# A two-layer hybrid decoder on eight cores: order of loads, forget chain by tile, and finer side work beside attention

**Trace summary.** How to read it: one execution, slowest core, us unless ns; L and a number is a source line. 1 busy time by engine, 2 the same in 40 slices (tenths; PEclk the granted TensorE clock), 3 DMA queues, 4 the chain that set the end, 5 groups by cost and what they waited for, 6 DMA issues and landing times.

```text
span 2629.8 us, 37299 instructions; the slowest of 8 cores (2619.2 to 2629.8 us)
## 1 busy us (share of the span) xinstructions
PE 2365.3 (90%) x13658; PEld 1178.6 (45%) x13888; DVE 1170.1 (44%) x1806; ACT 955.3 (36%) x1385; POOL 196.7 (7%) x217
## 2 busy tenths in 40 slices
PE   0668888999999999999996889899999999999997
PEld 0235555444444444444443555444454444444443
DVE  1532366444344553434464226753443545443345
ACT  0245667323253421120233556743224343112023
POOL 2200000111110100000020000011101000000000
PEclk9978898999999999999997889899999999999998
DMA  9012043354560032233450204225547003233303
GB/s 192 4 12 25 18 65 58 48 63 49 88 89 1 1 41 36 38 40 41 74 126 11 25 10 73 37 52 67 63 77 100 1 0 39 34 41 41 41 9 128
DMA packets 188385, 128.90 MB, mean 49 GB/s; under 512 B 21296, under 2 KB 163632, under 8 KB 188208
## 3 DMA queue, kind: packets, MB, share of 16 engines
q0 software_dynamic: 157776, 80.98, 25.7%
q1 hardware_dynamic: 30432, 45.52, 6.2%
HBM read 190.27 MB, written 16.78 MB: 79 GB/s over the span
## 4 chain that ended last, share of the span: by engine, by line
PE 79%; ACT 5%; DVE 5%; DMA 4%; issue 4%; SPq 2%; POOL 0%; ACTq 0%; DVEq 0%; POOLq 0%
PE ps L477 79%; ACT pb L433 3%; DMA wf<-w_in 2%; SPq L469 2%; DVE A L446 1%; DMA wide<-w_xqT 1%; DVE x L446 1%; ACT sq L433 1%; DVE T L446 0%; ACT px L433 0%; DMA wsl<-w_in 0%; DVE qT L453 0%; ACT T L433 0%; DVE E L694 0%; DVE dT L446 0%
## 5 line engine op out<-in xcount | busy, mean ns | idle before, releaser
L477 PE MATMUL ps<-A,wsl 128*128 128x512 bf16 x4229 | 972.8, 384 | 39.3 <-DVE A L446 16.8
L477 PEld LDWEIGHTS ps<-A,wsl 128*128 128x128 bf16 x4352 | 426.0, 99 | 546.1 <-issue 65.0
L477 PE MATMUL ps<-hid,wsl 128*128 128x512 bf16 x2006 | 446.0, 379 | 2.3
L433 ACT ACTIVATE T<-ps 128x512 f32<-128x512 f32 x288 | 171.0, 597 | 612.9 <-PE ps L477 600.9
L439 DVE TENSOR_TENSOR x<-ps,x 128x512 f32<-128x512 f32 x320 | 220.1, 691 | 318.0 <-PE ps L477 317.9
L433 ACT ACTIVATE pb<-ps 128x1024 bf16<-128x1024 f32 (+1 forms) x320 | 283.6, 894 | 159.2 <-PE ps L477 142.5
L477 PEld LDWEIGHTS ps<-hid,wsl 128*128 128x128 bf16 x2048 | 200.3, 98 | 241.8 <-issue 0.4
L439 DVE TENSOR_TENSOR hid<-T 128x512 bf16<-128x512 f32 x256 | 176.0, 692 | 245.6 <-ACT T L433 245.4
L433 ACT ACTIVATE sq<-x 128x512 bf16<-128x512 f32 x224 | 131.4, 624 | 253.8 <-PE ps L477 226.3
L446 DVE SCALAR_TENSOR_TENSOR T<-T,ps 128x512 f32<-128x512 f32 x160 | 107.0, 686 | 257.6 <-PE ps L477 228.2
L477 PE MATMUL ps<-qT,kT 70*128 70x512 bf16 x480 | 146.8, 381 | 24.1 <-ACT pb L433 22.2
(11 more groups left out here) (122 smaller groups left out, 1833.7 us busy)
## 6 DMA issues: line engine op xcount, KB each, us to landing
wsl<-w_ff POOLq DMA_DIRECT2D x64, 512.0 KB, 5.8
wsl<-w_in POOLq DMA_DIRECT2D x39, 512.0 KB, 10.0
x<-xT SPq DMA_DIRECT2D x64, 256.0 KB, 10.3
wsl<-w_xkv POOLq DMA_DIRECT2D x16, 512.0 KB, 13.9
xsave<-x SPq DMA_DIRECT2D x32, 256.0 KB, 3.7
x<-xsave SPq DMA_DIRECT2D x32, 256.0 KB, 5.8
outT<-x SPq DMA_DIRECT2D x32, 256.0 KB, 3.9
wsl<-w_out POOLq DMA_DIRECT2D x8, 512.0 KB, 13.8
```

The costliest lines, as they stand in the source:

```text
L433: P.add("act", [lambda h: h.activation(out=o, in_=i_, func=func, scale=sc, bias=bi)], [out], [in_] + more, 175 + 0.833 * size(out) + 90 * ...
L477: fns.append(lambda h, o=o, l_=l_, r_=r_, start=start, stop=stop, kw=kw: h.matmul(o, lhsT=l_, rhs=r_, start=start, stop=stop, **kw))
```

**Starting point.**

| | before |
|---|---|
| median of the runs | 2633.73 us (lowest 2632.83) |
| the profiled execution, its own time | 2631.68 us |
| its span, slowest core | 2629.8 us |
| spans of the eight cores | 2619.2 to 2629.8 us |
| TensorE busy (PE) | 2365.3 us, 90% of the span |
| VectorE (DVE) / ScalarE (ACT) busy | 1170.1 us / 955.3 us |
| loads and stores | 128.90 MB, 49 GB/s in the mean |
| mean granted TensorE clock | 0.958 on the slowest core |

**Computes.**

```python
for l in range(DEPTH):
    h = rmsnorm(x, norm_mix_g[l])
    proj = h @ w_in[l]
    logf = log_sigmoid(proj[..., OFF_F:OFF_C] + b_forget[l])
    zc = gelu(proj[..., OFF_C:OFF_G])
    gates = sigmoid(proj[..., OFF_G:] + b_gate[l])
    y_a = pool_mixer(a, pool_w[l], pool_scale[l]) @ w_branch_a[l]
    y_b = forgetting_attention(q, k, v, logf) @ w_branch_b[l]   # bias F[t]-F[s], F = cumsum(logf)
    y_c = spatial_gating(zc, sgu_norm_g[l], sgu_w[l], sgu_b[l]) @ w_branch_c[l]
    x = x + (gates_a * y_a + gates_b * y_b + gates_c * y_c) @ w_out[l]
    hx, hm = rmsnorm(x, norm_xattn_g[l]), rmsnorm(mem, norm_mem_g[l])
    xk, xv = split(hm @ w_xkv[l])
    x = x + softmax(hx @ w_xq[l] @ xk.T / 16) @ xv @ w_xo[l]    # per head
    hf = rmsnorm(x, norm_ffn_g[l])
    x = x + square(relu(hf @ w_ff1[l])) @ w_ff2[l]
return rmsnorm(x, final_norm_g)
```

**Modification.**

- Tiles are placed on whole pages of 256 bytes instead of 64. In the scheduler, a matmul operation that follows another is ready when TensorE is free, not after the latency.
- At the start x comes tile by tile, later tiles after stated earlier loads; weights likewise (`after=`). The forget weights come by one load, and VectorE copies them to the three places.
- The forget chain is done for each tile of 512 positions with a carried sum (`run`); so are the row copies.
- Attention on the first pair begins when two tiles are projected; the other two tiles are its fill. The gating's v part moves to pair 1, pooling stays with pair 2, the gating's u part is with pair 3.
- Side products are split into operations of 4 to 8 matmuls (`chunk`).
- The memory norm and the memory keys and values move from the gate stage to attention of pair 3.
- In cross-attention, the last `out_proj` and two norms move into the loop, and the reciprocals stay in PSUM.
- The last tile of the MLP ends in pieces of 256, 128 and 128 positions.

```diff
-                ready[s_] = max(ready[s_], done)
+                ready[s_] = max(ready[s_], free["pe"] if e == "pe" and ops[s_].eng == "pe" else done)
...
-                top[0] += (n + 63) // 64 * 64
+                top[0] += (n + PAGE - 1) // PAGE * PAGE
...
+        wf1 = place("wf1", [128, 8, 8], BF16)
...
-        def mms(items):
+        def mms(items, chunk=None):
+            if chunk is not None:
+                for i in range(0, len(items), chunk):
+                    mms(items[i:i + chunk])
+                return
...
-        for t in range(NTT):
+        first_w = []
+        def load_x(t):
+            cond = [[], first_w, [xsl(3, 1)], [xsl(3, 2)]][t]
             for dc in range(8):
-                dma("sp", xsl(dc, t).ap, xT[dc, :, t * TT:(t + 1) * TT], [xsl(dc, t)], [], 262144)
+                dma("sp", xsl(dc, t).ap, xT[dc, :, t * TT:(t + 1) * TT], [xsl(dc, t)], cond, 262144)
+        load_x(0)
...
         def load_wf3(l_):
+            dma("pool", wf1[:, :, :].ap, w_in[l_, :, OFF_F:OFF_F + 8].rearrange("(kc p) n -> p kc n", p=128), [wf1[:, :, :]], [], 33000)
             for r in range(3):
-                v = wf3[:, :, 32 * r:32 * r + 8]
-                dma("pool", v.ap, w_in[l_, :, OFF_F:OFF_F + 8].rearrange("(kc p) n -> p kc n", p=128), [v], [], 33000)
+                copy(wf3[:, :, 32 * r:32 * r + 8], wf1[:, :, :])
...
-            if l == 0:
-                load_wf3(0)
...
                     for off in (OFF_Q, OFF_K, OFF_V):
-                        three.append(Wts([((slice(0, 8), slice(0, 128)), c128(off, 0))]))
+                        three.append(Wts([((slice(0, 8), slice(0, 128)), c128(off, 0))], after=[xsl(5, 0)]))
+                        if off == OFF_Q:
+                            first_w.append(three[0][:, 0:1, 0:1])
+                        if off == OFF_K:
+                            load_wf3(0)
+                    for t in range(1, NTT):
+                        load_x(t)
...
-            def qk_rows(hc):
+            def qk_rows(hc, t):
...
-                    for r in range(3):
-                        src = P3[32 * r + hh:32 * r + hh + 1, :]
-                        for v in (qT[s_][hi][64 + r:65 + r, :], kT[s_][hi][67 + r:68 + r, :]):
-                            dma("sp", v.ap, src.ap, [v], [src], 4096, group=("rows", l, hc, hi))
+                    c = slice(t * TT, (t + 1) * TT)
+                    src = P3[hh:hh + 65, c]
+                    for v in (qT[s_][hi][64:67, c], kT[s_][hi][67:70, c]):
+                        dma("sp", v.ap, P3.t[hh:hh + 65:32, c], [v], [src], 4096, group=("rows", l, hc, hi, t))
...
-            def forget():
-                for t in range(NTT):
-                    mms([(ps[0:72, t, :], wf3[:, dc, :], Asl(dc, t), dc == 0, dc == 7, {}) for dc in range(8)])
+            def forget(t, bk):
+                b = bk()
+                E2, tmpb = et_rr()
+                c = slice(t * TT, (t + 1) * TT)
+                mms([(ps[0:72, b, :], wf3[:, dc, :], Asl(dc, t), dc == 0, dc == 7, {}) for dc in range(8)], 4)
...
+                a, r = E2[:, :].ap, (run[:, :].ap if t > 0 else 0.0)
...
+                copy(run[:, :], E2[:, 511:512])
...
-            qkv_w(0)
-            bk0 = RR(range(4, 8))
-            for t in range(NTT):
-                if l == 0:
-                    norm_x(t, vb)
-                if t == 0:
-                    qk_init(0)
-                qk_proj(0, t, bk0)
-                v_proj(0, t, bk0)
-            forget()
-            qk_rows(0)
-            qk_init(1)
...
+            qkv_w(0)
+            start_done = [xsl(7, 3)] if l == 0 else []
+            bk0, bkf, bkn = RR(range(4)), RR((4, 5)), fb
+            qk_init(0)
+            for t in range(2):
+                if l == 0:
+                    norm_tile(lambda dc: xsl(dc, t), vb, lambda dc: Asl(dc, t), bank=bkn())
+                for f in qkv(0, t, bk0):
+                    f()
+                forget(t, bkf)
+                qk_rows(0, t)
...
+            at0 = attention(0)
+            merge(at0[:12], norm0(2) + qkv(0, 2, fb) + frow(2) + norm0(3) + qkv(0, 3, fb) + frow(3))
+            merge(at0[12:], [lambda: qk_init(1)] + allqkv(1) + rows(1))
+            merge(attention(1), [lambda: qkv_w(1), lambda: qk_init(2)] + both(allqkv(2), gate_v) + rows(2))
+            merge(attention(2), both(allqkv(3), pool_) + rows(3))
...
+            kv = [lambda q=q, dst=dst, off=off: mem_kv(q, dst, off) for dst, off in ((xkT, 0), (xvT, D)) for q in range(4)]
+            mem_load()
+            merge(attention(3), gate_u[:1] + [mem_norm] + both(gate_u[1:], kv))
...
-            mem_norm()
...
-                for q in range(2):
-                    mem_kv(2 * (jp % 2) + q, (xkT, xvT)[jp // 2], (jp // 2) * D)
...
+                if t == 0:
+                    out_proj(3, xo_b)
...
+                    for c0, w in (((0, 256), (256, 128), (384, 128)) if last and t + 1 == NTT else ((0, TT),)):
+                        for j in range(8):
+                            ff2(j, t, c0, w)
```

More of the change, by code:

```diff
@@ L184, in order @@
             streams[e].append(i)
+            op.snap = now
             for s_ in succ[i]:
-                ready[s_] = max(ready[s_], done)
+                ready[s_] = max(ready[s_], free["pe"] if e == "pe" and ops[s_].eng == "pe" else done)
                 nd[s_] -= 1
@@ L378, in put @@
                 at = self.at
-                self.at += (n + 63) // 64 * 64
+                self.at += (n + PAGE - 1) // PAGE * PAGE
                 assert self.at <= self.end, (name, self.at - self.end)
@@ L509, in build, with __init__ @@
             loads = 0
-            def __init__(self, pieces, shape=(8, 256)):
+            def __init__(self, pieces, shape=(8, 256), after=()):
                 while Wts.n % NWS in Wts.held:
@@ L522, in __init__ @@
                     nb = 128 * 4 * size(v)
-                    dma("pool", v.ap, src.rearrange("(kc p) n -> p kc n", p=128), [v], [], nb, group=("w", Wts.loads))
+                    dma("pool", v.ap, src.rearrange("(kc p) n -> p kc n", p=128), [v], list(after), nb, group=("w", Wts.loads))
             def __getitem__(self, idx):
@@ L567, in norm_tile, with proj @@
                 stt(dst(dc), src(dc), col(gcol + dc), r_[:, 0:tw], ALU.mult, ALU.mult)
-        def proj(w, c0, rhs, b, n=TT, nk=8):
-            mms([(ps[:, b, 0:n], w[:, kc, c0:c0 + 128], rhs(kc), kc == 0, kc == nk - 1, {}) for kc in range(nk)])
+        def proj(w, c0, rhs, b, n=TT, nk=8, chunk=None):
+            mms([(ps[:, b, 0:n], w[:, kc, c0:c0 + 128], rhs(kc), kc == 0, kc == nk - 1, {}) for kc in range(nk)], chunk)
         def norm_x(t, gcol):
@@ L599, in build @@
             pb = [xr_.put("pb", [128, 2, 512], BF16) for i in range(3)]
[L600 to L603, removed]
+            P3 = place("P3", [72, S], BF16, CR + 12288)
+            E2t = [place("E2", [72, 512], F32, XR + 2048 * i) for i in range(2)]
+            tmpt = [place("tmpb", [72, 512], BF16, XR + 4096 + 1024 * i) for i in range(2)]
+            et_rr = RR(list(zip(E2t, tmpt)))
+            run = place("run", [72, 1], F32, XR + 6144)
             mr = Area(MR, 32768)
@@ L639, in qkv_w @@
                     for off in (OFF_Q, OFF_K, OFF_V):
-                        three.append(Wts([((slice(0, 8), slice(0, 128)), c128(off, 0))]))
+                        three.append(Wts([((slice(0, 8), slice(0, 128)), c128(off, 0))], after=[xsl(5, 0)]))
[5 more added lines that the diff above has]
+                        load_x(t)
                     for w, off in zip(three, (OFF_Q, OFF_K, OFF_V)):
                         v = w[:, :, 128:256]
-                        dma("pool", v.ap, c128(off, 1).rearrange("(kc p) n -> p kc n", p=128), [v], [], 524288)
+                        dma("pool", v.ap, c128(off, 1).rearrange("(kc p) n -> p kc n", p=128), [v], [xsl(7, 1)], 524288)
                 else:
-                    three = [Wts(full(w_in[l, :, off + pair * 256:off + pair * 256 + 256])) for off in (OFF_Q, OFF_K, OFF_V)]
+                    three = [Wts(full(w_in[l, :, off + pair * 256:off + pair * 256 + 256]), after=start_done if pair else ()) for off in (OFF_Q, OFF_K, OFF_V)]
                 wq[pair] = three
@@ L657, in qk_rows, with q_proj @@
                     hh = 2 * hc + hi
-                    for r in range(3):
-                        src = P3[32 * r + hh:32 * r + hh + 1, :]
-                        for v in (qT[s_][hi][64 + r:65 + r, :], kT[s_][hi][67 + r:68 + r, :]):
-                            dma("sp", v.ap, src.ap, [v], [src], 4096, group=("rows", l, hc, hi))
-            def qk_proj(hc, t, bk):
+                    c = slice(t * TT, (t + 1) * TT)
+                    src = P3[hh:hh + 65, c]
+                    for v in (qT[s_][hi][64:67, c], kT[s_][hi][67:70, c]):
+                        dma("sp", v.ap, P3.t[hh:hh + 65:32, c], [v], [src], 4096, group=("rows", l, hc, hi, t))
+            def q_proj(hc, t, which, bk):
                 s_ = hc
```

(169 more changed lines are left out.)

2 lines of the change are left out of this document (1 added, 1 removed).

**Predicted.** TensorE was taken to bound the kernel almost everywhere outside the start and the two attention stages. Terms 50 + 65 + 20 + 4 = 139 us gave about 2495, rounded to 2500 us for new waits; range 2450 to 2560.

**Outcome.** Change in run time: -7.2%.

The changed kernel takes 2444.62 us (median); the ratio to the kernel before is 0.9285, 95% interval 0.9263 to 0.9306, so it gains about 188 us.

A forecast was written before the change was run, and what follows sets the result against it.

The forecast's parts named there:

- Shared pages hold the start: Kernel start: shared 256-byte pages delay the first matmul to 75.41 us; whole pages and reordered loads gain 50 us.
- Attention: half of the idle 137.6 us: Both layers' attention stages: early attention, chain by tile and smaller pieces give TensorE other work; 65 us gained.
- A quarter of the clock's 79 us: Attention stages: full clock would cut busy time by some 79 us; a quarter, 20 us, was taken.
- Nothing for cross-attention: Cross-attention: no gain priced, as TensorE was called near full outside the start and attention stages.
- The end, 4 us: End of the kernel: halving the last tile gains 4 us.
- The way to slower: Start and attention: late forget-weight copies hold norms, finer pieces wait 35 us per layer; about 2650 us; slower 0.02.

The follow-up runs named there:

- four tiles first: The changed kernel with all four tiles projected before attention on the first pair, the forget chain still by tile: 2440.63 us, ratio 0.9278.

**Why the direction held and the size was off.**

The largest single cause of the measured gain is that tiles no longer share a 256-byte page, by which this program finds its dependences. That edit alone made the kernel before 93 us faster (ratio 0.9646, interval 0.9627 to 0.9665), half of the 188 us of the whole change. It works in two places. With only the permanent tiles on whole pages the kernel gained 32 us: the first matmul needs ones, which shared a page with the forget weights, and came at 11 instead of 75 us. With only the three exponential tiles of attention on pages of their own it gained 41 us: value products that read one of these tiles had to wait for the next step's exponential, which writes its neighbour on the same page, and the stretch from first scores to first gates fell from 287.7 to 266.7 us in layer 0 and from 287.4 to 265.9 in layer 1. All tiles on whole pages brought it to about 255 us in both.

- *Shared pages hold the start.* Right, and the only place where the prediction looked for them. The term, 50 us, set the landing of the first x and weights, 25 us, against the first matmul at 75; but what needs the weights is the first projection, which stood at 98.5 us and came at 22.8. The guess of the landing was good, and the subtraction was from the wrong event. The first matmul itself came 64 us earlier, but this is not 64 us of time: with the permanent tiles alone on whole pages it came as early, at 11.11 us, and the kernel gained 32 us, for TensorE then idled 27 of the next 81 us, with x and weights still landing at 144 GB/s, and stood 32.5 us beside the forget chain before the first scores at 131.3 us (168.3 before). What the start alone is worth in the changed kernel was not run.
- *Attention: half of the idle 137.6 us from early attention, the chain by tile and smaller pieces.* This is the step that failed (half would have been 69; 65 was taken). Attention and start together gave 109.2 us in layer 0 and 55.1 in layer 1; less the 64 of the first matmul that is 100 us where the prediction had 85 with its clock term, so the size was near, by luck, as the reasons were mostly others. Undone in the changed kernel, early attention cost nothing (2440.6 us), whole side products cost 5 to 8 us, and the chain over all positions took 26 us more than with four tiles first, part of it from where that kernel put a temporary tile: together 34 us at most, for what was priced at 65. Most of the rest came from pages: 32 us in each layer's stretch from scores to gates. The prediction had seen the rule on pages, and the waits for exponentials in the trace, and did not ask whether those tiles shared pages too.
- *A quarter of the clock's 79 us.* Too little for these stretches: with whole pages alone TensorE was busy 227 us with one layer's attention at a granted clock of 0.96 instead of 249 at 0.85. A short wait taken away paid twice here. The Trainium skill says likewise ("TensorE: Matmul & The Clock Gate", section "HAM oscillation — how this bites in real kernels") that a kernel whose TensorE keeps pausing for data moves between the two clocks; the trace agrees, by these two figures.
- *Nothing for cross-attention.* It gave 15.8 us by the stage lengths (273.4 to 261.1, 267.5 to 264.0), and the prediction, which called all stretches but the start and attention near full, had no term for it. The four kernels with the old order took 540.9 to 549.8 us for these two stages together, the four with the new one 525.1 to 526.4. TensorE's idle time in layer 0's stage fell from 15.5 to 3.8 us, where the last output projection and two norms now stand inside the loop. This part was not run alone.
- *The end, 4 us.* The last stage, the MLP with the end, gave 1.4. Layer 0's MLP stage gave 5.3 without a term, in part because work moved over the cut behind it (1814 weight loads in it instead of 1833).
- *The way to slower.* It needed late copies of the forget weights in VectorE's queue; they ran at 11.15 us, as the load was issued at 1.57, ahead of x. Its finer pieces were to wait more often; TensorE waited for exponentials 50 times instead of 94. Its sum, 2633 + 70 - 50, prices the waits alone: norms held until 70 us would have taken the 50 back as well.

The sum was 139 us against 187 between the two profiled spans: 14 us short at the start, 15 in attention, 16 in cross-attention and 5 in layer 0's MLP stage, and 3 too much at the end. The range ended at 2450 us, 5 us above the time. Beyond whole pages there are 94 us more; 82 of them are idle time of TensorE that went (197.2 us with whole pages alone, 115.5 in the changed kernel). What stays open is how some 60 of the 94 divide among the order of loads, the moved memory products, cross-attention and the scheduler's new rule for matmuls, none of which was run alone; the stages place 40 of the 94 before layer 0's output projection, 20 in layer 1's counterpart, 25 in cross-attention and 9 in the MLPs.

**What to carry to other kernels.**

Where dependences are found by blocks of memory, lay out every tile on whole blocks first, and look again at each short repeated wait: if the buffers of a ring lie end to end on parts of a block, a reader of one waits for the writer of the next. A wait put down to a transfer that the instruction doesn't need is the sign of it. Price a removed wait from the first event that truly needs what stays, ask which wait stands behind it, and count the clock of the whole stretch with it.

**What the runs showed that was not expected.**

Attention begun on two tiles puts the first scores 37.6 us earlier (55.6 against 93.2) and gains nothing: from 35 to 110 us TensorE is busy 53.8 us in one kernel and 53.7 in the other, at a granted clock of 0.75 and 0.84. Starting thin work earlier was no gain by itself here.

The load of the forget weights moves 16 KB, and at the start of the kernel before it was slow. Its three loads there, issued one after another, on the chain that ended last:

```profile
10.66 46.22 DMA wf<-w_in
57.42 13.64 DMA wf<-w_in
71.59 3.69 DMA wf<-w_in
```

The three loads for layer 1, issued from 135.58 us on, landed in 3.2, 3.1 and 2.8 us. The Trainium skill ("DMA: Bandwidth & Descriptors", section "Specifications") asks for pieces of at least 512 bytes for full rate; here they have 8 values of 4 bytes. No run here shows what the small pieces cost: they are the same in all six loads, so they don't explain a range from 2.8 to 46.2 us. In the first 66 us the queues moved 192 GB/s, from 132 to 200 us 11 GB/s; that the full queues are the reason is argued from these rows, not tried.
